# Remainder of the split weights before the scan in VectorE's slot of a fused attention and delta-rule stage

**Trace summary.** How to read it: one execution, slowest core, us unless ns; L and a number is a source line. 1 busy time by engine, 2 the same in 40 slices (tenths; PEclk the granted TensorE clock), 3 DMA queues, 4 the chain that set the end, 5 groups by cost and what they waited for, 6 DMA issues and landing times. The chain is left out here.

```text
span 4040.4 us, 47234 instructions
## 1 busy us (share of the span) xinstructions
PE 3520.2 (87%) x15832; PEld 2529.5 (63%) x15833; DVE 1568.8 (39%) x2203; ACT 1605.1 (40%) x2853; POOL 843.3 (21%) x779
## 2 busy tenths in 40 slices
PE   7999999999788888888886999985699999999980
PEld 5778888888677677777775454543455555555550
DVE  5444000000097888888884243444211111111115
ACT  5563110111176777777774122221233333333336
POOL 5121111111144343433431211110000110010100
PEclk9999999999899999999997999986799999999995
DMA  6112222212212201210103320213375565666828
GB/s 202 47 63 78 78 71 69 78 65 75 81 40 57 49 26 44 57 50 26 45 29 130 123 104 17 87 42 125 127 279 212 188 230 202 246 244 231 297 103 337
DMA packets 240005, 470.28 MB, mean 116 GB/s; under 512 B 22640, under 2 KB 101488, under 8 KB 231536
## 3 DMA queue, kind: packets, MB, share of 16 engines
q1 hardware_dynamic: 221136, 400.14, 29.2%
q0 software_dynamic: 18720, 68.17, 4.5%
HBM read 365.51 MB, written 102.76 MB: 116 GB/s over the span
## 5 line engine op out<-in xcount | busy, mean ns | idle before, releaser
L1042 POOL TENSOR_TENSOR C_att<-C_sig,C_prod 128x512 f32<-128x512 f32 (+2 forms) x320 | 346.0, 1088 | 498.8 <-DVE C_prod L1100 429.1
L332 PE MATMUL B_bank_acc<-h_h_hi,B_w_hi 128*128 128x512 f32 x1376 | 371.2, 392 | 0.0
L332 PE MATMUL B_bank_acc<-h_h_lo,B_w_hi 128*128 128x512 f32 x1376 | 367.8, 389 | 0.0
L332 PE MATMUL B_bank_acc<-h_h_hi,B_w_lo 128*128 128x512 f32 x1376 | 367.8, 389 | 0.0
L1986 PE MATMUL G_bank_g<-w_wg,G_hT 128*128 128x512 f32 x704 | 327.7, 620 | 45.1 <-issue 27.5
L1991 PE MATMUL G_bank_u<-w_wu,G_hT 128*128 128x256 f32 x1408 | 311.1, 379 | 0.0
L2003 PE MATMUL G_bank_y<-w_wd,G_aT 128*128 128x512 f32 x704 | 309.4, 592 | 0.0
L1991 PEld LDWEIGHTS G_bank_u<-w_wu,G_hT 128*128 128x128 f32 x1408 | 267.5, 190 | 55.1 <-issue 21.1
L332 PEld LDWEIGHTS B_bank_acc<-h_h_hi,B_w_hi 128*128 128x128 f32 x1376 | 258.4, 188 | 56.9 <-issue 3.8
L332 PEld LDWEIGHTS B_bank_acc<-h_h_hi,B_w_lo 128*128 128x128 f32 x1376 | 258.3, 188 | 53.7
L332 PEld LDWEIGHTS B_bank_acc<-h_h_lo,B_w_hi 128*128 128x128 f32 x1376 | 258.3, 188 | 53.7
(11 more groups left out here) (339 smaller groups left out, 6144.2 us busy)
## 6 DMA issues: line engine op xcount, KB each, us to landing
w_wg<-in_we_gate_dram SPq DMA_DIRECT2D x32, 2048.0 KB, 10.6
w_wu<-in_we_up_dram SPq DMA_DIRECT2D x32, 2048.0 KB, 15.5
w_wd<-in_we_down_dram SPq DMA_DIRECT2D x32, 2048.0 KB, 20.1
proj_d<-B_cols_area SPq DMA_DIRECT2D x44, 1024.0 KB, 4.4
B_w<-in_w_in_dram SPq DMA_DIRECT2D x44, 512.0 KB, 4.5
E_gates<-proj_d SPq DMA_DIRECT2D x16, 1024.0 KB, 7.7
H_y<-y_d SPq DMA_DIRECT2D x16, 1024.0 KB, 20.5
C_d_qkvT<-proj_d SPq DMA_DIRECT2D x16, 768.0 KB, 4.7
```

Source lines behind the costliest of these rows:

```text
L332: last = nc.tensor.matmul(acc[s][j][:, :], x[s][:, k, :], y[:, k, j * BLK:(j + 1) * BLK], start=(k == 0 and n == 0), stop=(k == KD - 1 and ...
L1042: nc.gpsimd.tensor_tensor(att[s % NATT][:, first:BLK], sig[s % NSIG][:, first:BLK], prod[s % NPROD][:, first + 1:BLK + 1], ALU.mult).then_ ...
```

**Timings so far.**

| what | value |
| --- | --- |
| median of 3 runs | 4037.99 us (4036.33 to 4047.78) |
| the profiled execution's own time | 4042.22 us |
| its span | 4040.4 us |
| first and last start of the remainder (L1106), x320 | 1118.8 and 2177.7 us |
| busy in 1450 to 1650 us: PE, DVE, ACT, POOL | 169.78, 164.72, 145.93, 79.41 us |
| the scan, 128x513, x192 | mean 1499 ns |
| the remainder, x320 | mean 585 ns |

**Computes.**

```python
def stick_breaking_attention(q, k, v):
    ...
        z = jnp.einsum('bhqd,bhkd->bhqk', qi, k).astype(jnp.float32) * scale
        mask = key_pos[None, :] < q_pos[:, None]
        log_beta = jax.nn.log_sigmoid(z)
        log_keep = jnp.where(mask, jax.nn.log_sigmoid(-z), 0.0)
        later = lax.cumsum(log_keep, axis=3, reverse=True) - log_keep
        a = jnp.where(mask, jnp.exp(log_beta + later), 0.0)
        return jnp.einsum('bhqk,bhkd->bhqd', a.astype(v.dtype), v)
    ...

def gated_delta_rule(q, k, v, g, beta):
    ...
    a = jnp.where(strict, beta * kk * gamma, 0.0)
    rhs = jnp.concatenate([v * beta, k * beta * jnp.exp(g)[..., None]], axis=-1)
    sol = lax.linalg.triangular_solve(a, rhs, left_side=True, lower=True, unit_diagonal=True)
    ...
    def step(state, inp):
        q_i, k_i, u_i, w_i, qk_i, gl_i = inp
        v_new = u_i - jnp.einsum('bhck,bhkv->bhcv', w_i, state)
        o_i = jnp.einsum('bhck,bhkv->bhcv', q_i, state) + jnp.einsum('bhcj,bhjv->bhcv', qk_i, v_new)
        state = state * jnp.exp(gl_i)[..., None, None] + jnp.einsum('bhck,bhcv->bhkv', k_i, v_new)
        return state, o_i
```

**Modification.** In every slot VectorE issues the remainder of unit n + 1 first and the scan of step n + 7 after it. The prologue ahead of the loop and all other engines are as they were.

```diff
                     for n in range(NS):
+                        if more or n + SPLIT < NS:
+                            low_part(head, n + SPLIT)
                         if more or n + SCAN < NS:
                             scan(head, n + SCAN)
-                        if more or n + SPLIT < NS:
-                            low_part(head, n + SPLIT)
                         if more and n - 1 in Q_AT:
                             q_part(head + 1, NQB - 1 - Q_AT[n - 1], Q_AT[n - 1])
                         stages(delta, n)
```

**Forecast.** No single engine was taken as full; a loop through TensorE, ScalarE and VectorE's predicated copies holds the mixing stage. Losses of 42 us less 20 us given back make +22 us, to 4060 us, range 4018 to 4095.

**Outcome.** New time over old: 1.0084, so slower.

| | before | after |
| --- | --- | --- |
| median | 4037.52 us (4036.33 to 4047.78, 4 runs) | 4072.09 us (4070.06 to 4080.39, 4 runs) |
| ratio to before | | 1.0084, 95% interval 1.0062 to 1.0105 |
| span of the profiled execution | 4040.4 us | 4068.3 us |
| mixing stage, first to last start of the remainder | 1058.9 us | 1093.0 us |
| VectorE busy, whole span | 1568.8 us | 1563.4 us |

What follows compares the result with a forecast made beforehand.

Steps and rivals of the forecast that it cites:

- The mechanism and the sign: Mixing stage: VectorE's wait for ScalarE's split comes to light, delaying copies and TensorE; slower by over 0.3%, chance 0.55.
- the slot taken as the example: Slot with the split ending at 1547.71: copies end at 1551.2 instead of 1549.91, TensorE stands about 1.0 us.
- The term for the late slots: Two slots of a chunk where ScalarE does four more copies: TensorE loses 1.0 us each, in 16 chunks.
- The term for the other copy slots: Some three other slots of each of 16 chunks: 0.2 us lost each, the split ending about 0.5 us earlier.
- the 20 us given back: Slots of the gates: the remainder ends 1.3 us earlier, saving 20 of TensorE's 25.5 us wait before its transposes.
- the sum of +22 us: Whole kernel: 42 us lost in the slots with a late split less 20 us given back, to 4060 us.
- the two loss terms: Per chunk 2 x 1.0 us where ScalarE copies more and 3 x 0.2 us elsewhere; 42 us over 16 chunks.
- the lateness of the scan costs nothing: Mixing stage: the later scan has more than a slot to spare before GpSimd's product is needed; no cost.

**Why the kernel became slower, and where the prediction missed.**

**The cause.** With the remainder at the head of VectorE's slot, VectorE waits for ScalarE's split with the 1.28 us scan still to do behind it. Before, the scan filled that wait. In the slots whose split comes late, the wait and the scan add up in front of the delta rule's predicated copies, and TensorE stands until they are made: its wait for them rose from 7.4 to 32.2 us, VectorE's for the split from 69.9 to 138.8 us, and the kernel went from 4037.5 to 4072.1 us (ratio 1.0084, 1.0062 to 1.0105). Of the 34.1 us by which the mixing stage grew, 24.8 us are idle time of TensorE. A turn of the stage has 40 slots, and 12 of them hold those copies. With the old order in these 12 and the new one in the other 28, the kernel ran as before (ratio 0.9992). With the new order in just the four slots of a turn that lie behind four extra ScalarE copies (7 and 11 of each chunk of 20), it cost 27 us (ratio 1.0067), 23.7 us of it in the mixing stage. And with one of those groups of ScalarE copies taken out of the split's way, 17.5 us of the stage's loss came back, 15 of them in the two slots concerned, which returned to their old lengths, while the same move in the kernel before changed nothing (ratio 0.9995).

**TensorE's clock has a part of it.** The other 9.3 us of the 34.1 are busy time of TensorE: 912.5 instead of 903.2 us for the same work. The trace grants the lower clock level (0.5 of full speed, 1.2 GHz) for 146.8 us of the stage instead of 105.8. TensorE was busy for 113.8 us under that level instead of 87.0, and its 512-column value products, by the medians, took 775 ns there against 477 ns at full speed. From that the extra 26.8 us cost an estimated 10 us. The stretches that grew lie mainly in slots 22 and 33 of a turn, in which TensorE idles for 2 and for 4 us. The four kernels with the new order outside the copy slots had 130 to 160 us at the lower level, the four others 92 to 113 us. No run held the clock fixed, so that the order of VectorE's work brings this about is not shown. The prediction had no term for it. The four late slots cost their 24 us without it: the kernel with the new order there alone had 92.2 us at the lower level.

**The mechanism and the sign were forecast; in the slot taken as the example the effect was smaller.** The prediction took slot 7 of a turn, in the trace before, and shifted it: VectorE waits for the split, the copies come 1.3 us later, TensorE stands about 1.0 us. After the change TensorE's product came 0.7 us later against the split in that very slot, with 0.55 us of its own idle time in the record.

**The term for the late slots was somewhat too large.** It took 1.0 us for each of the four slots of a turn behind ScalarE's extra copies, 32 us in all. In the run that changed only these slots the slots with the product behind them grew by 0.81, 0.32, 1.08 and 0.84 us, 24 us.

**The term for the other copy slots was wrong by itself.** It took 0.2 us for three more slots in every chunk, 10 us. Changing all twelve copy slots cost no more in the mixing stage (1082.6 us) than changing the four (1082.5 us). VectorE did wait there as well, 0.6 to 1.4 us in slots 5, 13, 15 and 25 of a turn, but little of it reached TensorE: its wait for the copies was 29.5 us with all twelve changed and 26.8 us with the four, and the stage was no longer.

**The step that failed most is the 20 us given back.** The prediction took 20 of the 25.5 us that TensorE waited for the remainder as a gain. With the new order everywhere but in the copy slots, where that gain should have stood alone, the stage was only 0.8 us shorter. The wait did shrink, by 10.2 us under the change and by 13.7 us where the copy slots kept the old order. But the wait for ScalarE's sigmoids, which free the score banks, grew by 15.6 and 14.6 us. In the slots where the delta rule's gates are made, TensorE got ahead by 1.1 us in slot 1 of a turn and gave 1.2 us back in slot 2, where it needed a bank that ScalarE had not read yet. ScalarE read it when it always had: 8.3 us after the turn's first value product, before the change and with the old order kept in the copy slots alike. In that second kernel TensorE's idle time did fall by 5.6 us in all, but its busy time grew by 4.8 us, at a clock of 0.94 instead of 0.95. A wait in front of an engine is a gain only if the next thing it needs is ready sooner too; here that was ScalarE's queue, which the change did nothing to speed up.

**About 10 us come from the two parts together.** The mixing stage lost 34.1 us under the full change, 23.8 with the new order in the copy slots alone, and gained 0.8 with it in the others. The missing 10 us appear only when both parts are in. Much of it shows in slots 14 and 26 of a turn, which follow copies: TensorE idled there for 0.62 and 0.30 us before and for 0.59 and 0.37 us under the full change, but not at all with the old order kept in the copy slots. That is a gain of 7 us in 8 turns which the full change does not have. Slots 15, 22 and 34 grew by 0.5 to 0.7 us under the full change. No run isolated the cause. So the sum of +22 us against +34 measured is short by 20 us of gain that did not come and 10 us that no single part shows, less 18 us by which the two loss terms were set too high (8 and 10 us): 22 + 20 + 10 - 18 = 34. The forecast of 4060 us came within 12 us of the measured 4072.1 in part by luck, as these errors went opposite ways.

**That the lateness of the scan costs nothing was right.** The forecast gave the scan more than a slot to spare before GpSimd needs its result, and took its delay as free. TensorE's wait for GpSimd's weights was 16.7 us before and 14.2 after. Even with the scan put behind the copies, the slowest variant of all at 4087.2 us, it was 16.6 us; there the time was lost to three other small VectorE operations that now found a scan in front of them (38 us of TensorE's waits), beside 17 us more busy time of TensorE at the lower clock of 0.93. The scan is the piece that may be late, but it is also the longest piece, and it delays whatever stands behind it.

The Trainium skill, Perfetto Trace Analysis, section Optimization Strategy, advises to look for the gaps on the engine to be sped up, to find the semaphore and the instruction that end each, and to make those dependencies start sooner. The trace agrees with half of it: the gaps on TensorE named the remainder, and making it sooner closed 10.2 us of them, but the wait for the next releaser, the sigmoids, grew by 15.6 us.

**What to carry to other kernels.**

In an in-order queue, use the long operation with slack as filling: put it in front of the operation that has to wait for another engine, not behind it, as long as the short one is not itself late by that. Before moving an operation up, look at when its input arrives in every kind of slot, not on average: here 4 slots of 40, those where the producer has extra work ahead, set most of the result. And count a wait that you remove as a gain only after you have looked at what the same engine would wait for next.

**What the runs showed of the hardware.**

- A scan of 513 columns took 1.28 us and the remainder of 512 columns 0.66 us on VectorE in one slot of the trace before, nearly two to one for almost the same number of columns. The Trainium skill, DVE: opcode table, instruction layouts, handler registers and perf-mode slots, section 6, Datapath and trigger behaviour, says that the built-in scan runs at half throughput; the trace agrees.
- The same scan took 1.81 us in some slots. The mean of the 192 scans of 513 columns that continue an earlier one was 1499 ns before and 1415 ns after; so the change made the scans cheaper by 16 us in sum while the kernel became slower. The traces show what goes with it. Before, 95 of them met no GpSimd work and took 1.27 us in the mean (at most 1.29), and 80 ran beside a GpSimd operation for over 0.5 us and took 1.78 us; after, the counts were 136 and 54, with means of 1.27 and 1.77 us. No run varied this by itself.
- In the mixing stage TensorE's 512-column value products took 477 ns at the full clock and 775 ns where the lower level, 1.2 GHz, was granted (medians, before and after the change alike). The lower level was granted for 105.8 us of the stage before and 146.8 us after, and most of it began in slots 1, 2, 22 and 33 of a turn, those in which TensorE idled longest (1.6 to 4.4 us each).
